# Spare rows left out of the residual additions, and a new order of the last two expert blocks

## What was changed

The addition to the residual gets a bound on its row index, so that rows with index 1280 or more are not transferred. In the tail, the up product of the last block goes ahead of the down product of the block before it, and the turn of the last hidden rows stands between the two halves of that down product. The last down product is cut in halves with the products that add up equal rows (`same_rows`) between them; it has its own buffers for the turned hidden rows, and its own place in PSUM. VectorE and ScalarE follow in the new order: on VectorE, the two sums into `z_b` move ahead of the norms of blocks 7 and 8, where they followed all the norms but the last. Two semaphores that only mark waits are shared with an earlier stage. The diff, without that stage's part:

```diff
@@ -2043,6 +2043,8 @@
     hid = over("hid", [P, FE], at["a_lo"])
     h_hi = over("hid_hi", [P, FT, P], at["rec_hi"], F32R)
     h_lo = over("hid_lo", [P, FT, P], at["rec_lo"], F32R)
+    l_h_hi = over("last_hid_hi", [P, FT, P], at["g_ffn"], F32R)
+    l_h_lo = over("last_hid_lo", [P, FT, P], at["v_tok"], F32R)
     g_final = over("g_final", [P, D], at["k_pre"])
     z = [over(f"cz{s}", [P, D], at[f"xh{s}"])[:, :] for s in range(2)]
     z += [t[:, i * D:(i + 1) * D] for t in (*raw_u, *raw_d) for i in range(2)]
@@ -2068,9 +2070,9 @@
     ps_h = ps[:, 6, :]
     ps_rows = ps[:, 7, 0:P]
     ps_same = ps[:, 2:4, :]
-
-    waited = sem("e_waited")
-    waited_sp = sem("e_waited_sp")
+    ps_last = ps[:, 0:2, :]
+
+    waited = waited_sp = mixed["waited"]
     g_arrived, u_arrived, d_arrived = (raw_in[w] for w in ("w_gate", "w_up", "w_down"))
     g_hi_done, u_hi_done, d_hi_done = sem("e_g_hi_done"), sem("e_u_hi_done"), sem("e_d_hi_done")
     g_lo_done, u_lo_done, d_lo_done = sem("e_g_lo_done"), sem("e_u_lo_done"), sem("e_d_lo_done")
@@ -2229,7 +2231,7 @@
             pool.wait_ge(y_out, m + 2)
             pool.sem_inc(waited, 1)
             pool.indirect_dma_start(h2_dram, bass.IndirectOffsetOnAxis(ap=ix_y[:, 0:1], axis=0), y[:, :], None,
-                                    compute_op=ALU.add).then_inc(y_added, 16)
+                                    compute_op=ALU.add, bounds_check=REAL - 1, oob_is_err=False).then_inc(y_added, 16)
 
         pool.wait_ge(recycled, 1)
         pool.wait_ge(mixed["r_lo_done"], NB)
@@ -2338,19 +2340,24 @@
                                       hid[:, c * 2 * P + k:(c + 1) * 2 * P:KDN], ident[:, :])
             mm.then_inc(hid_turned, 1)
 
-        def down(m, ready, need, his, los):
+        def down_half(c, out, x_hi, x_lo, his, los):
+            for k in range(KDN):
+                for i in range(2):
+                    cols = slice(k * D + i * BANK, k * D + (i + 1) * BANK)
+                    for j, (h, w) in enumerate(((x_hi, his), (x_hi, los), (x_lo, his))):
+                        mm = pe.matmul(out[:, i, :], h[:, c * KDN + k, :], w[c][:, cols],
+                                       start=(c == 0 and k == 0 and j == 0), stop=(c == 1 and k == KDN - 1 and j == 2))
+            mm.then_inc(d_used, 1)
+
+        def down(m, between=None):
             pe.wait_ge(h_lo_done, m + 2)
 
             pe.wait_ge(y_out, m + 1)
             for c in range(2):
-                pe.wait_ge(ready, need + c)
-                for k in range(KDN):
-                    for i in range(2):
-                        cols = slice(k * D + i * BANK, k * D + (i + 1) * BANK)
-                        for j, (h, w) in enumerate(((h_hi, his), (h_hi, los), (h_lo, his))):
-                            mm = pe.matmul(ps_y[:, i, :], h[:, c * KDN + k, :], w[c][:, cols],
-                                           start=(c == 0 and k == 0 and j == 0), stop=(c == 1 and k == KDN - 1 and j == 2))
-                mm.then_inc(d_used, 1)
+                pe.wait_ge(d_lo_done, 2 * m + 1 + c)
+                down_half(c, ps_y, h_hi, h_lo, d_hi, d_lo)
+                if c == 0 and between:
+                    between()
 
         pe.wait_ge(mixed["u_t_out"], 2 * NB + 1)
         pe.wait_ge(mixed["u_t_last"], 1)
@@ -2362,7 +2369,7 @@
         turn_hid(0)
         up(1, x1_hi, x1_lo)
         turn_x(2)
-        down(0, d_lo_done, 1, d_hi, d_lo)
+        down(0)
         pe.wait_ge(table_in, 16)
         most = blocks_less_2(pe)
         with pe.Fori(0, most - 1) as i:
@@ -2370,24 +2377,27 @@
             turn_hid(i + 1)
             up(i + 2)
             turn_x(i + 3)
-            down(i + 1, d_lo_done, 2 * i + 3, d_hi, d_lo)
+            down(i + 1)
 
         def same_rows(i):
             pe.matmul(ps_same[:, i, :], same[:, :], y[:, i * BANK:(i + 1) * BANK], start=True, stop=True).then_inc(same_added, 1)
 
         gate(most + 1)
         turn_hid(most)
+        up(most + 1)
         pe.wait_ge(rows_done, 2)
         pe.transpose(ps_rows, rows_b[:, :], ident[:, :]).then_inc(rows_turned, 1)
-        down(most, d_lo_done, 2 * most + 1, d_hi, d_lo)
-        up(most + 1)
+        down(most, lambda: turn_hid(most + 1))
+        pe.wait_ge(h_lo_done, most + 3)
+        pe.wait_ge(l_lo_done, 1)
+        down_half(0, ps_last, l_h_hi, l_h_lo, g_hi, g_lo)
         pe.wait_ge(same_done, 1)
         pe.wait_ge(y_out, most + 2)
         pe.wait_ge(x_lo_done, most + 2)
         same_rows(0)
-        turn_hid(most + 1)
         same_rows(1)
-        down(most + 1, l_lo_done, 1, g_hi, g_lo)
+        pe.wait_ge(l_lo_done, 2)
+        down_half(1, ps_last, l_h_hi, l_h_lo, g_hi, g_lo)
 
     @block.scalar
     def _(act):
@@ -2423,7 +2433,7 @@
                 act.wait_ge(hid_done, n)
             act.activation(silu[:, :], ps_g[:, :], ACT.Silu).then_inc(silu_done, 1)
 
-        def hid_split(m):
+        def hid_split(m, h_hi=h_hi):
             act.wait_ge(hid_turned, m + 1)
             act.activation(h_hi[:, :, :], ps_h[:, :].rearrange("p (k c) -> p k c", c=P), ACT.Copy).then_inc(h_hi_done, 1)
 
@@ -2482,14 +2492,11 @@
             act.wait_ge(last_in[c], 16)
             act.wait_ge(g_used, 2 * most + 4)
             act.activation(g_hi[c][:, :], raw_g[c][:, :], ACT.Copy).then_inc(l_hi_done, 1)
+        hid_split(most + 1, l_h_hi)
         act.wait_ge(x_turned, most + 2)
-        for b in range(2):
-            square_z(b)
+        square_z(0)
         y_from_psum(most, ix_a)
-        for b in range(2, 5):
-            square_z(b)
-        hid_split(most + 1)
-        for b in range(5, NB):
+        for b in range(1, NB):
             square_z(b)
         act.wait_ge(summed, 1)
         square_of(NB, z_a)
@@ -2532,7 +2539,7 @@
                 dve.wait_ge(hid_turned, n)
             dve.tensor_tensor(hid[:, :], ps_u[:, :], silu[:, :], ALU.mult).then_inc(hid_done, 1)
 
-        def hid_split(m):
+        def hid_split(m, h_hi=h_hi, h_lo=h_lo):
             dve.wait_ge(h_hi_done, m + 1)
             dve.tensor_tensor(h_lo[:, :, :], ps_h[:, :].rearrange("p (k c) -> p k c", c=P), h_hi[:, :, :].bitcast(F32),
                               ALU.subtract).then_inc(h_lo_done, 1)
@@ -2585,41 +2592,41 @@
             dve.scalar_tensor_tensor(out=rows, in0=rows, scalar=rstd[:, b:b + 1], in1=g_final[:, :],
                                      op0=ALU.mult, op1=ALU.mult).then_inc(normed, 1)
 
+        hid_split(most)
         dve.wait_ge(tail_listed, 2)
         dve.tensor_copy(rows_b[:, :], ix_b[:, 0:1].to_broadcast([P, P])).then_inc(rows_done, 1)
         dve.tensor_copy(row_a[:, :], ix_a[:, 0:1]).then_inc(rows_done, 1)
-        hid_split(most)
         last_down(0)
+        hidden(most + 1)
+        last_down(1)
         dve.wait_ge(rows_done, 2)
         dve.wait_ge(rows_turned, 1)
         dve.tensor_scalar(same[:, :], ps_rows, row_a[:, 0:1], None, ALU.is_equal).then_inc(same_done, 1)
+        hid_split(most + 1, l_h_hi, l_h_lo)
         dve.wait_ge(same_done, 1)
         dve.tensor_reduce(doubled[:, :], same[:, :], AX.X, ALU.max).then_inc(same_done, 1)
         dve.wait_ge(same_done, 2)
         dve.scalar_tensor_tensor(out=ix_own[:, :], in0=doubled[:, :], scalar=float(4 * ROWS), in1=row_a[:, :],
                                  op0=ALU.mult, op1=ALU.add).then_inc(same_done, 1)
-        last_down(1)
         dve.wait_ge(g_in, 16)
-        for b in range(2):
+        for b in range(5):
             norm(b, z[b])
         dve.wait_ge(a_in, 16)
         dve.wait_ge(y_out, most + 2)
         dve.tensor_tensor(z_a, z_a, y[:, :], ALU.add).then_inc(summed, 1)
-        norm(2, z[2])
-        hidden(most + 1)
-        norm(3, z[3])
-        hid_split(most + 1)
-        for b in range(4, NB):
+        for b in range(5, 7):
             norm(b, z[b])
-        norm(NB, z_a)
-
         dve.wait_ge(same_added, 2)
         dve.wait_ge(b_in, 16)
         dve.tensor_tensor(z_b, z_b, ps_same.rearrange("p b c -> p (b c)"), ALU.add).then_inc(summed, 1)
+        norm(7, z[7])
         dve.wait_ge(summed, 2)
         dve.wait_ge(d_used, 2 * most + 4)
-        dve.scalar_tensor_tensor(out=z_b, in0=ps_y[:, :, :].rearrange("p b c -> p (b c)"), scalar=ix_b[:, 1:2].bitcast(F32),
+        dve.scalar_tensor_tensor(out=z_b, in0=ps_last.rearrange("p b c -> p (b c)"), scalar=ix_b[:, 1:2].bitcast(F32),
                                  in1=z_b, op0=ALU.mult, op1=ALU.add).then_inc(summed, 1)
+        for b in range(8, NB):
+            norm(b, z[b])
+        norm(NB, z_a)
         norm(NB + 1, z_b)
```

More of the change, by code:

```diff
@@ L1925, in _ @@
         run(dve, step)
-    return raws, raw_in, dict(y_done=y_done, y_read=y_read, u_out=u_out, u_done=u_done, h2_out=h2_out, listed=listed, r_lo_done=r_lo_done,
+    return raws, raw_in, dict(waited=waited, y_done=y_done, y_read=y_read, u_out=u_out, u_done=u_done, h2_out=h2_out, listed=listed, r_lo_done=r_lo_done,
                               logits_done=logits_done, u_t_out=u_t_out, first_listed=first_listed, picked=(picked, NB + 1),
```

## The program it belongs to

```python
def run_block(args):
    tok, e = args
    xb = u_pad[tok]
    hid = jax.nn.silu(xb @ w_g[e]) * (xb @ w_u[e])
    return hid @ w_d[e]
...
yb = yb * row_gate[:, None].astype(yb.dtype)
return jnp.zeros((n + 1, d), yb.dtype).at[row_tok].add(yb)[:n]
...
h = h + hier_moe(rmsnorm(h, p['ln_ffn_g']), p)
return rmsnorm(h, ln_final_g)[:, N_META:]
```

## The kernel as it stood

| | before |
|---|---|
| median of three runs | 1221.57 us (1220.7 to 1222.38) |
| the profiled execution | 1220.13 us, span 1218.3 us |
| PE busy | 1162.6 us (95%) |
| VectorE (DVE) busy | 922.0 us (76%) |
| ScalarE (ACT) busy | 841.3 us (69%) |
| GpSimd (POOL) busy | 249.1 us (20%) |
| DMA | 294.06 MB, mean 241 GB/s |
| `h_dram<-y_sb,ix_y`, the addition to the residual | 33 issues, median 10.7 us to landing |

### Its profile

One profiled execution on the slowest core, in us unless ns is written; L12 is line 12 of the kernel. 1 busy time (PEld: TensorE's weight loads), 2 busy tenths in 40 slices (PEclk: granted clock), 3 DMA queues, 4 the chain that ended last, 5 costly groups with the idle time before them and its releaser, 6 DMA issues.

```text
span 1218.3 us, 21079 instructions
## 1 busy us (share of the span) xinstructions
PE 1162.6 (95%) x6030; PEld 993.7 (82%) x6030; DVE 922.0 (76%) x1214; ACT 841.3 (69%) x1042; POOL 249.1 (20%) x260
## 2 busy tenths in 40 slices
PE   5999999988999999989999999999999999999993
PEld 5999999976888888877788788888888888888872
DVE  5756887457777778769888866566888888888876
ACT  5537889557656666656777855556877877877765
POOL 2120000110111111121422322222322322332320
PEclk9999999999999999999999999999999999999988
DMA  7241111263233332367999897888999999999988
GB/s 292 70 135 38 44 38 36 54 187 90 97 110 113 85 100 84 127 219 285 398 389 391 337 316 260 304 273 302 399 381 377 392 385 376 392 383 364 403 307 325
DMA packets 68071, 294.06 MB, mean 241 GB/s; under 512 B 12981, under 2 KB 23606, under 8 KB 43442
## 3 DMA queue, kind: packets, MB, share of 16 engines
q1 hardware_dynamic: 48626, 252.63, 52.9%
q0 software_dynamic: 19392, 40.77, 13.9%
HBM read 262.97 MB, written 37.62 MB: 247 GB/s over the span
## 4 chain that ended last, share of the span: by engine, by line
PE 63%; DMA 20%; DVE 8%; ACT 3%; issue 3%; SPq 2%; POOL 0%; DVEq 0%; ACTq 0%; POOLq 0%
PE ps L2303 16%; PE ps L741 16%; DMA raw_w_gate<-in_w_gate 15%; PE ps L1368 8%; PE ps L2351 8%; PE ps L1320 3%; PE ps L763 2%; DVE g_lo L2508 2%; ACT g_hi L2401 2%; PE ps L1286 2%; DMA raw_w_up<-in_w_up 2%; PE ps L1297 2%; PE ps L1346 1%; PE ps L2290 1%; DMA z_a<-h_dram,ix_a 1%
## 5 line engine op out<-in xcount | busy, mean ns | idle before, releaser
L2508 DVE TENSOR_TENSOR g_lo<-raw_w_gate,g_hi 128x2048 fp32r<-128x2048 f32 x64 | 145.1, 2289 | 41.5 <-ACT g_hi L2401 41.3
L2508 DVE TENSOR_TENSOR d_lo<-raw_w_down,d_hi 128x2048 fp32r<-128x2048 f32 x62 | 140.1, 2289 | 43.6 <-ACT d_hi L2401 43.6
L2508 DVE TENSOR_TENSOR u_lo<-raw_w_up,u_hi 128x2048 fp32r<-128x2048 f32 x64 | 144.0, 2285 | 5.6 <-ACT u_hi L2401 5.5
L2401 ACT ACTIVATE g_hi<-raw_w_gate 128x2048 fp32r<-128x2048 f32 x64 | 120.8, 1912 | 36.7 <-DMA raw_w_gate<-in_w_gate 30.2
L2401 ACT ACTIVATE u_hi<-raw_w_up 128x2048 fp32r<-128x2048 f32 x64 | 120.7, 1911 | 16.8 <-DMA raw_w_up<-in_w_up 16.7
L741 PE MATMUL ps<-h_hi,w_hi 128*128 128x432 f32 (+2 forms) x368 | 127.3, 346 | 0.6 <-DVE w_lo L586 0.6
L741 PE MATMUL ps<-h_lo,w_hi 128*128 128x432 f32 (+2 forms) x368 | 126.0, 342 | 0.0
L741 PE MATMUL ps<-h_hi,w_lo 128*128 128x432 f32 (+2 forms) x368 | 125.9, 342 | 0.0
L2401 ACT ACTIVATE d_hi<-raw_w_down 128x2048 fp32r<-128x2048 f32 x62 | 116.6, 1910 | 10.2 <-DMA raw_w_down<-in_w_down 10.2
L2351 PE MATMUL ps<-d_hi,hid_hi 128*128 128x512 f32 x272 | 111.7, 411 | 0.4 <-DVE hid_lo L2537 0.4
L2351 PE MATMUL ps<-d_lo,hid_hi 128*128 128x512 f32 x272 | 107.8, 396 | 0.0
(11 more groups left out here) (372 smaller groups left out, 2665.2 us busy)
## 6 DMA issues: line engine op xcount, KB each, us to landing
raw_w_gate<-in_w_gate SPq DMA_DIRECT2D x64, 1024.0 KB, 10.8
raw_w_up<-in_w_up SPq DMA_DIRECT2D x64, 1024.0 KB, 12.3
raw_w_down<-in_w_down SPq DMA_DIRECT2D x62, 1024.0 KB, 12.0
w_raw<-in_w_in SPq DMA_DIRECT2D x14, 512.0 KB, 3.5
xh<-in_x SPq DMA_DIRECT2D x10, 512.0 KB, 3.3
h_dram<-xh SPq DMA_DIRECT2D x10, 512.0 KB, 4.3
u_dram<-u SPq DMA_DIRECT2D x10, 512.0 KB, 5.2
k_win<-k_dram POOLq DMA_DIRECT2D x12, 384.0 KB, 5.5
```

The costliest lines, as they stand in the source:

```text
L2401: act.activation(hi[c][:, :], raw[c][:, :], ACT.Copy).then_inc(hi_done, 1)
L2508: dve.tensor_tensor(lo[c][:, :], raw[c][:, :], hi[c][:, :].bitcast(F32), ALU.subtract).then_inc(lo_done, 1)
```

## Forecast, written ahead of the run

TensorE was taken to bound the expert blocks, the DMA engines the end. An earlier addition and a shorter store queue, against a later store start, summed to 1.5 to 2 us less: 1219.8 us, between 1217.7 and 1221.9.

## Measured

Run time went down by 0.55%.

| | before | changed |
|---|---|---|
| median of five runs | 1222.38 us (1220.7 to 1223.41) | 1216.66 us (1215.15 to 1217.02) |
| span of the profiled execution | 1218.3 us | 1214.8 us |
| PE busy | 1162.6 us (95%) | 1160.5 us (96%) |
| DMA | 294.06 MB | 286.45 MB |

The changed kernel is faster: the ratio is 0.9945, with a 95% interval of 0.9924 to 0.9965, 5.7 us by the medians. The two profiles differ by only 3.5 us. In the changed kernel's profiled execution TensorE's clock was low for a while in a part that the change does not touch (0.66 from 552 to 556 us, against 1.00 before; a second profile of the kernel before has 0.74 there), and the first turn of hidden rows, which comes right after that part, starts 1.5 us later (571.92 instead of 570.41 us).

The account below looks back on a forecast made before the run.

Parts of the forecast that it names:

- fewer added rows buy nothing in the loop of expert blocks: Long stage of expert blocks: TensorE, busy for all 100 us of 700 to 800, bounds it; fewer added rows gain nothing.
- the last addition lands about 2.5 us sooner: At the end: without spare rows the addition, 8.54 us from 1171.42, lands about 2.5 us sooner; the residual's loads follow it.
- a mean of 43% of spare rows: Additions to the residual: of 35 blocks of 128 rows, for 2560 assigned rows, about 43% is spare.
- the DMA engines limit the end: From the residual's loads, about 1180.0, to the last store: DMA engines are the limit, share 1.03 from 1200 to 1205.
- the end comes 1.5 to 2 us sooner: Sum at the end: last store lands near 1211 instead of 1212.5, two scatters keep 5.8 us; 1.5 to 2 us less.
- the last store start 1.2 us later, at 1206.3: Last store: starts near 1206.3 instead of 1205.08, as the last block's two sums now precede the last two stored blocks.
- take 4.5 to 5 us: Last store: its queue is shorter by 2.5 us, so it needs 4.5 to 5 us instead of 7.42.
- 2.49 us of sums in place of 1.4 us of hidden work: VectorE before the last store: last block's sums, 1.21 and 1.28 us, replace 1.4 us of hidden work that moves away.
- little waits for TensorE in the new order: Tail: new order fills TensorE's idle time from 1172 to 1180; it ends near 1194 instead of 1202, but little waits.
- ScalarE's first square starts near 1184.5 us: Tail: first square, at 1184.91 before, hardly starts sooner; last block's turned hidden rows are split ahead of it until about 1184.5.

## Afterwards

### Why the prediction was wrong

The prediction was 1219.8 us, between 1217.7 and 1221.9; measured were 1216.66 us, faster than that whole range. The main cause of the 5.7 us is the bound on the rows of the additions. With the bound alone put into the kernel before, it took 1217.41 us against 1222.59, a ratio of 0.9948 (0.9927 to 0.9969), where the whole change has 0.9945 (0.9924 to 0.9965); with the new order alone it took 1223.07 us, a ratio of 0.9995 (0.9974 to 1.0016).

**That fewer added rows buy nothing in the loop of expert blocks: this step failed.** It was read from 100 us, 700 to 800, in which TensorE was busy throughout. That stretch was not the whole loop. In others the DMA engines were full (from 1000 to 1150 us their share was 1.02, and TensorE was busy for 149.21 of 150 us): gate weights arrived late, their split held up the split of `x` behind it, and TensorE waited. In the kernel before it waited for the low part of `x` 6 times between 575 and 1174 us. In a second profile of the kernel before, one wait of 1.87 us for it goes back to gate weights for which ScalarE had waited 3.04 us, and the clock was 0.79 over the next 8 us. With the bound in the loop, the stretch from the first turn of hidden rows to that of the last block but one took 601.3 us on average, without it 604.0, in three profiles each: about 2.7 us, half of the measured gain, which the prediction had at nothing. After 700 us the three with the bound have no such wait left, and the three without it lose 1.2 to 2.5 us to them.

**That the last addition lands about 2.5 us sooner: close, but for another reason in part.** From the turn of the last block but one, the loads behind the addition began 2.9 us sooner (3.38 instead of 6.30 us). The addition, from issue to the first load, took 6.8 instead of 8.6 us. The other 1.1 us is that it was issued sooner: before, ScalarE's copy of the product out of PSUM started at 1169.51 us, behind a split of up weights that had waited for its transfer until 1167.68; in the changed kernel it started at 1168.23, as soon as the product was done. That goes with the bound too: the issue came 2.3 us ahead of that turn in the kernel before, 2.2 with the new order alone, and 3.1 with the bound alone. The prediction names a mean of 43% of spare rows; this addition has 106 of 128. So the transfer lost far more bytes than the mean, and its time fell by less than forecast.

**That the DMA engines limit the end, and that the end comes 1.5 to 2 us sooner: the sum was too small, and the limit is not settled.** From the turn of the last block but one to the end it is 41.19 us, against 44.56 and 43.90 in two profiles of the kernel before, 2.7 to 3.4 less. The prediction had the last store start 1.2 us later, at 1206.3 (its own terms, 2.49 us of sums in place of 1.4 us of hidden work, give 1.1), and take 4.5 to 5 us; it started at 1205.01 and took 3.94. The term left out is the start of VectorE's norms: the first began at 1186.55 instead of 1187.77 us, 1.2 us sooner. From there to the start of the last store it took 18.46 instead of 17.31 us, about the 1.1 us more that its terms give, so the two cancel.

In five profiles, with the old order and the new, the time from the first load of the residual to the landing of the last store was 31.3 to 32.7 us, so nearly all that the first load gains goes to the end. The engines moved 419 GB/s from 1200 to 1205 us in both kernels; but VectorE was busy for 4.93 of these 5.00 us in the changed kernel, and no run shows which of the two sets the length. The Trainium skill, "DMA: Bandwidth & Descriptors", section "Anatomy of one DMA — SWDGE (gpsimd) path", gives bytes over 436 GB/s as the variable part of a transfer. The 419 GB/s come within 4% of that rate, but an estimate by it for the 11.57 MB that the changed kernel moved from the first load to that landing is 26.5 us, against 31.96 measured, so the bytes alone do not give the length.

**That little waits for TensorE in the new order: right.** Its last product starts at 1192.86 instead of 1202.11 us and its clock stays at 1.00 until then, yet the order alone gained nothing. On top of the bound it may bring some tenths of a microsecond: from the first turn to the end the profiles have 642.88 us with it and 643.08 without it, which is too near to tell apart, and the times (1216.66 and 1217.41 us) do not settle it either.

**That ScalarE's first square starts near 1184.5 us: right in its cause, forecast 0.8 us too late.** It started at 1183.70, behind the split of the last hidden rows, for whose turn ScalarE had waited 4.71 us. That is 1.2 us sooner than 1184.91 before, and the norms began sooner by as much.

How the 5.7 us divide between the loop and the end is known from profiles, one of each kernel, and less from times: with the bound taken from the last addition alone, the kernel took 1219.84 us, a ratio of 0.9970 (0.9952 to 0.9987), halfway between the changed kernel and the new order alone, but with an interval that overlaps both others. By the medians it lies 2.75 us below the kernel before and 3.2 us above the changed one. The profile of that kernel is of its fastest execution, 1215.54 us. So the time shows that the loop has a part; how large the two parts are is an estimate from the profiles.

### What to carry to other kernels

A stage in which TensorE looks full has to be checked over its whole length: the few gaps decide what freed DMA time is worth, and the waits by engine show them with their count and longest case. In this kernel's end the time from the first load to the landing of the last store stayed at 31.3 to 32.7 us in either order, so a change was worth what it moved the first load; the new order of the engines' work only traded the start of the last store against its queue. A term that moves every later start, such as the first norm here, belongs in the sum as well as the work behind it. A bound on the row index of an indirect transfer left out padding with two more arguments, but the transfer did not shrink in time as in bytes: with 106 of 128 rows left out, the last addition came out only 1.2 to 1.9 us shorter, of 8.5.

### What was not expected of the hardware

An addition with 22 of its 128 rows left still took 6.7 us from issue to landing in the changed kernel, and 7.26 us with the bound alone, against 8.50 to 8.57 us for all rows in the runs without the bound on it. The median over all 33 additions fell only from 10.7 to 10.2 us. The rows left out stay as packets of 8 bytes, in full number. In the packets of the last addition in the changed kernel, the first starts 2.2 us after the issue (2.5 us before); a row left out takes 0.01 us and one of the other 22 rows 0.33 us, but the last of these starts 6.01 us after the issue. With the addition go 16 packets of 4 bytes: in the changed kernel ten of them have started by 2.4 us and the last at 6.36 us, where in the kernel before all start between 5.72 and 8.19 us. This would fit rows that lie on a few of the 16 DMA engines, which end late while the others are done; the packets do not name their engine, so it is not shown.

By the fit in the Trainium skill, "DMA: Bandwidth & Descriptors", section "Anatomy of one DMA — SWDGE (gpsimd) path" (2.0 us and bytes over 436 GB/s), an estimate for 22 rows of 4 KB would be 2.2 us, and for 128 rows 3.2 us; both measured times are far longer, while their difference, 1.2 to 1.9 us, is a little above the 1.0 us of the fit.

The same pause of TensorE can cost more than itself. After the 1.87 us in the second profile of the kernel before, the clock was 0.79 on average from 604 to 612 us, between its two levels of 1.2 and 2.4 GHz; that round took 21.84 us from turn to turn, 3.7 us more than the 18.14 us of an undisturbed one. In the changed kernel's profile a wait of 1.57 us at 622 us was followed by a clock of 1.00, and its round took 19.98 us.
